# Compressed branch: position encodings as two more columns of the block products, sums by constant matrices, weight splits in another order

## Chip, cores and metric

One core of one Trainium2 chip runs the whole program. The time is device microseconds of one execution.

## The reference

Two stacks of two layers each over 256 tokens of 1024 numbers. The second layer of the first stack has an attention with three branches, and one of them, the compressed branch, is what the change is about. It takes the keys (and the values) of four groups, cuts each into 15 windows of 32 tokens with a stride of 16, adds a position table, and passes each window of 32 x 64 numbers through a small network:

```python
def _compress(t, pos_emb, w1, b1, w2, b2):
    B, G, S, hd = t.shape
    nc = (S - NSA_CMP_LEN) // NSA_CMP_STRIDE + 1
    idx = jnp.arange(nc)[:, None] * NSA_CMP_STRIDE + jnp.arange(NSA_CMP_LEN)[None, :]
    blocks = (t[:, :, idx] + pos_emb).reshape(B, G, nc, NSA_CMP_LEN * hd)
    return jax.nn.gelu(blocks @ w1 + b1) @ w2 + b2
```

The first product is linear, so it can be made of the windows and of the positions apart and added. The queries then attend to the 15 compressed keys per group, beside the selected and the windowed branch. All matrices are float32 in the reference.

## The kernel before, in words

Five engines run their own instruction lists, tied by semaphores. Weights stream through SP's DMA queue in pieces of 1 MB into six places `raw`. Each piece is split into two float32r parts in one of three places `parts`: ScalarE copies the high part (`split_to`, L913, the instruction at L923) and VectorE subtracts to get the low part (`split_to`, L2112, at L2119). TensorE multiplies `three` products per block (L1362, L1366). ScalarE may split piece k when TensorE has used piece k-3 (`used`), VectorE follows ScalarE (`hi_done`), TensorE waits for VectorE (`lo_done`), and SP loads a piece when the one six before it is split. Each engine's order of splits among its other work is written out by hand.

The stretch in question lies between the projection of layer 1 and its attention. The pieces of weights there are, in order: the last of the projection (48 columns, the gates), `cmp_k_w1`, `cmp_v_w1` (the first weights of the compression of keys and of values), and four of the output projection.

- `evac_proj` (L983 on ScalarE, L2139 on VectorE) takes the projection's groups out of PSUM. For the last group of layer 1, `n == 48`: TensorE makes the gates turned, ScalarE copies them (L991), TensorE turns them (L1751), ScalarE and VectorE take one half each (L997, L2165). VectorE splits pieces ahead of a group only for `n > 48`, and again behind every group. Head squares (L1015, ScalarE), head sums (L2173, VectorE), a root on POOL (L901, L903), and head norms (L2188, VectorE) follow one another; the sums of the last heads stand in VectorE's list behind that split and ahead of the gates' half.
- `compress_turn` and `compress_in` (L1433, L1017, L2390) lay the windows out in `windows`: 128 rows (two tokens x 64), and for each of 8 token pairs a row of 128 columns. The positions go into `posr` as high and low part, 2 columns for each of 16 token pairs.
- `compress` on TensorE (L1737): for keys and values, 16 matmuls of the windows (120 stationary columns: 15 windows x high and low part x 4 groups) by the high and low part of w1, accumulated over 16 token pairs in one half of a bank (L1746); 16 matmuls of the positions by the same weights (2 stationary columns, L1756). ScalarE copies both results (L1320, L1321). Then four float32 matmuls each add the parts up and transpose (two by a 0/1 table of 120 rows, L1763, two by a table of ones with 2 rows, L1765; each is two records in the trace). VectorE adds b1 (L2408), GELU follows (L2409 to L2413, tanh at L1323), the second product (L1771), key norm with a root on POOL, and the last step L2434. Between these, `heads(1, ...)` turns the heads (L1457), for which the head norms must be done.
- In VectorE's main list (L2849 to L2856) the order is: `evac_proj`, the split of the first piece of the output projection, head norms, gates, `compress`, `attention(1)`. In ScalarE's, the same piece is split behind `evac_proj`.
- In attention, the scores L1472 and L1479 on TensorE are followed by reductions (L2220) on VectorE, exponentials on ScalarE, and so on in a pipeline of 16 steps. Products with the output projection's first pieces are mixed in from step 7 on (`first_columns`).

Of the kernel before, what the change touches and what calls it, by code (L numbers as in the profile page):

```python
# [68 lines left out]
C_ID, C_TRI, C_I512, C_BIN, C_I4, C_VALID, C_COS, C_SIN, C_SEL, C_OVER, C_CAP, C_STEP, C_W = (  # L69
    0, 128, 256, 768, 801, 805, 806, 822, 838, 898, 931, 932, 933)  # L70

# [6 lines left out]
def build(nc, A, out):  # L78
    ctx = ExitStack()
    with ctx:  # L80
# [16 lines left out]
        xs = sb("xs", [P, NT, D])  # L97
        NBAND = 8
        with nc.sbuf_tensor("first_band", [P, NB], F32):
            with nc.sbuf_tensor("tokens", [P, NT * D], F32) as tokens:  # L100
                pass
            with nc.sbuf_tensor("xsp", [P, 2, NT * D], F32R) as xsp:
                pass
# [5 lines left out]
        qkv = sb("qkv", [P, 6144])  # L109
        with nc.sbuf_tensor("windows", [P, 2, 8, 16 * 2 * NG], F32R) as windows:  # L110
            pass
# [26 lines left out]
        cmpden = sb("cmpden", [P, 8])  # L138
        gates = sb("gates", [P, NT, 48])
        cmpk = sb("cmpk", [16, 2, NG, HD])  # L140
        tab = sb("tab", [1, 2 * JOBS + 1], I32)
        pb = [ctx.enter_context(nc.psum_tensor(f"pb{i}", [P, 512], F32)) for i in range(8)]
# [41 lines left out]
        def win_part(rows, kv, i, g):  # L184

            return view(windows[rows, kv, :, :], NG * i + g, [[1, 2], [2 * NG, 16], [16 * 2 * NG, 8]])

# [3 lines left out]

        NWIN = 2 * NG * NCMP
        hidw = sbuf_s[:, 0:2, :]
        gate_t = sbuf_s[0:48, 2, :]
        hidp = xw[0:2].rearrange("p k s -> p (k s)").rearrange("p (v c) -> p v c", v=2)
        posr = hidT[:, 0, 0, 0:64].rearrange("p (v i l) -> p v i l", v=2, i=2)

# [709 lines left out]
        def _(act):  # L907
# [75 lines left out]
            def evac_proj(layer, hi):  # L983
                seg = SEG[layer]
                for g in range(PJ_AT[layer], hi):
                    pieces, n, dst = PJ[g]
                    if layer == 1 and g == PJ_AT[1] + 4:
                        compress_in()
                    if n == 48:
                        act.wait_ge(used[seg], pieces[-1][0] + 1)  # L990
                        nc.scalar.activation(gate_t, pb[2][0:n, 0:S], ACT.Copy).then_inc(win_a, 1)  # L991
                    split_to(seg, pieces[-1][0] + 3)
                    act.wait_ge(pj_ready, g + 1)
                    act.wait_ge(rstd_done, ROOT_AT[("norm", N_PROJ[layer])])
                    d = qkv_t(0)[:, dst:dst + n] if layer < 2 else qkv2[:, 0, dst:dst + n]
                    x = pb[2][:, S:S + n] if n == 48 else pb[(2 * g) % 4][:, 0:n]
                    nc.scalar.activation(d, x, ACT.Copy, scale=rstd(N_PROJ[layer], 0)).then_inc(pj_a, 1)  # L997
                    if layer < 2 and g - PJ_AT[layer] in HEADS_AT[layer]:
                        if layer and g == PJ_AT[1] + 4:
                            split_to(0, CMPW[0] + 1)  # L1000
                        head_squares(layer, HEADS_AT[layer].index(g - PJ_AT[layer]), g + 1)
# [15 lines left out]
            def compress_in():  # L1017

                for b in range(4):
                    act.wait_ge(cT_ready, 1)  # L1020
                    kv, g = b // 2, 2 * (b % 2)
                    for odd, rows in enumerate((slice(0, HD), slice(HD, P))):
                        nc.scalar.activation(win_part(rows, kv, 0, g), win_rows(pb[4 + b], odd), ACT.Copy).then_inc(cT_rounded, 1)
                nc.scalar.activation(posr[:, :, 0, :], g2T[:, H_POS:HEAD_ROWS].rearrange("p (v l) -> p v l", v=2), ACT.Copy)\
                    .then_inc(cT_rounded, 1)

# [276 lines left out]
            for f in range(2):  # L1303
# [7 lines left out]
                if f == 0:  # L1311
# [6 lines left out]
                    for kv in range(2):  # L1318
                        act.wait_ge(used[0], CMPW[kv] + 1)
                        nc.scalar.activation(hidw[0:NWIN, kv, :], pb[kv][0:NWIN, 0:2 * P], ACT.Copy).then_inc(win_a, 1)  # L1320
                        nc.scalar.activation(hidp[:, kv, :], pb[2 + kv][0:2, 0:2 * P], ACT.Copy).then_inc(win_a, 1)  # L1321
                    act.wait_ge(gel_in, 1)
# [25 lines left out]
        def _(pe):  # L1348
# [388 lines left out]
            def compress():  # L1737
# [3 lines left out]
                for kv in range(2):  # L1741
# [3 lines left out]
                    for l in range(CMP_LEN // 2):  # L1745
                        mm(pb[kv][0:NWIN, 0:2 * P], windows[:, kv, l % 8, 2 * NG * (l // 8):2 * NG * (l // 8) + NWIN],  # L1746
                           w1[:, :, P * l:P * (l + 1)], start=(l == 0), stop=(l == CMP_LEN // 2 - 1))
                    if kv == 0:
# [3 lines left out]
                        ins.then_inc(pj_ready, 1)  # L1752
                        pe.wait_ge(pj_a, PJ_AT[2])
                        pe.wait_ge(pj_v, PJ_AT[2])
                    for l in range(CMP_LEN // 2):
                        ins = mm(pb[2 + kv][0:2, 0:2 * P], posr[:, kv, :, l], w1[:, :, P * l:P * (l + 1)],  # L1756
                                 start=(l == 0), stop=(l == CMP_LEN // 2 - 1))
                    ins.then_inc(used[0], 1)
                for kv in range(2):
                    pe.wait_ge(win_a, 2 * kv + 3)  # L1760
                    hid = pb[kv][:, 256:256 + NG * NCMP]
                    for i in range(2):
                        mm(hid, hidw[0:NWIN, kv, P * i:P * (i + 1)], cst[0:NWIN, C_SEL:C_SEL + NG * NCMP], start=(i == 0), stop=False)  # L1763
                    for i in range(2):
                        ins = mm(hid, hidp[:, kv, P * i:P * (i + 1)], ones[0:2, 0:NG * NCMP], start=False, stop=(i == 1))  # L1765
                    ins.then_inc(cmp_ready, 1)
# [314 lines left out]
        def _(dve):  # L2081
# [57 lines left out]
            def evac_proj(layer, hi):  # L2139
                seg = SEG[layer]  # L2140
                for g in range(PJ_AT[layer], hi):
# [5 lines left out]
                    if layer == 1 and g == PJ_AT[1] + 4:  # L2147
                        compress_in()
                    if n > 48:
                        split_to(seg, pieces[-1][0] + 3)  # L2150
                    for part in range((1, 2, 0, 0)[layer]):
# [238 lines left out]
            def compress_in():  # L2390
# [3 lines left out]
                for b in range(4):  # L2394
                    dve.wait_ge(cT_rounded, 2 * b + 2)
                    kv, g = b // 2, 2 * (b % 2)
                    for odd, rows in enumerate((slice(0, HD), slice(HD, P))):
                        v.tensor_tensor(win_part(rows, kv, 1, g), win_rows(pb[4 + b], odd), win_part(rows, kv, 0, g).bitcast(F32),
                                        ALU.subtract).then_inc(cT_done, 1)
                dve.wait_ge(cT_rounded, 9)  # L2400
                v.tensor_tensor(posr[:, :, 1, :], g2T[:, H_POS:HEAD_ROWS].rearrange("p (v l) -> p v l", v=2),
                                posr[:, :, 0, :].bitcast(F32), ALU.subtract).then_inc(cT_done, 1)

            def compress():
                x, y = cmph[:, :, 0, 0:60], cmph[:, :, 1, 0:60]
                for kv in range(2):
                    dve.wait_ge(cmp_ready, kv + 1)
                    link(v.tensor_scalar(x[:, kv], pb[kv][:, 256:316], gT[:, G_B1 + kv:G_B1 + kv + 1], None, ALU.add))  # L2408
                link(v.tensor_tensor(y, x, x, ALU.mult))  # L2409
# [435 lines left out]
            for f in range(2):  # L2845
# [4 lines left out]
                if f == 0:  # L2850
                    evac_proj(1, PJ_AT[2])
                    split_to(0, OPW[1][0][0] + 1)
                    head_norms(1, 1)
                    nsa_gates()
                    compress()
                    attention(1)  # L2856
            for l in range(2):
# [8 lines left out]
def shape_constants():  # L2866
# [13 lines left out]
    for w in range(NCMP):  # L2880
        for i in range(2):
            for g in range(NG):
                c[2 * NG * w + NG * i + g, C_SEL + NCMP * g + w] = 1.0
    c[:, C_VALID] = np.arange(P) >= CMP_LEN - 1
# [45 lines left out]
```

## Time and profile before

| | |
|---|---|
| time, median of 3 runs | 1872.38 us (1872.03 to 1877.14) |
| time of the profiled execution | 1876.49 us |
| its span | 1874.7 us |
| TensorE busy, matmuls | 95% of the span |
| VectorE, ScalarE, POOL busy | 45%, 38%, 6% |
| mean granted clock of TensorE | 0.99 |
| the stretch of the change | about 416 to 440 us of the span |

The profiler reads one execution. A matmul's busy time includes overlap with its neighbours, so a full TensorE in the table is not one at its peak; start times tell more. A timeline merges equal instructions that stand together, and the bracket behind a row says how long the engine stood idle before it and what ended that.

### The profile page before, as it was taken

The page shows a single profiled execution, that of the slowest core. Times are in us where ns is not written, and L with a number is a line of the kernel's source. Part 1 is how long each engine was busy: PE and PEld are TensorE (multiplying, and loading weights), DVE is VectorE, ACT ScalarE, POOL GpSimd, SP SyncE. Part 2 cuts the span into 40 slices and gives each one's busy share as a digit, 9 for nine tenths or more (in the row PEclk, how much of TensorE's full clock was granted, in tenths as well). Part 3 has the DMA queues.
Part 4 walks back from the last instruction along what each step waited for, and adds up shares of the span by engine and source line. Part 5 has one row for each costly group of instructions (what it writes and reads, how often), then busy time and mean ns, then how long its engine had stood idle before and what let it go on. Part 6 is the DMA issues. An engine that isn't in the chain of part 4 may idle for free.

```text
span 1874.7 us, 26258 instructions
## 1 busy us (share of the span) xinstructions
PE 1784.4 (95%) x10171; PEld 1142.2 (61%) x10171; DVE 847.4 (45%) x1532; ACT 705.3 (38%) x1205; POOL 105.6 (6%) x148
## 2 busy tenths in 40 slices
PE   8999999998999999999999898889999999988887
PEld 6779998886699997975334333334985334333333
DVE  4766556668765657874111111114785112111113
ACT  5554333656643335543222222223543222222223
POOL 3330000112200000010000000000010000000000
PEclk9999999998999999999999999999999999999999
DMA  9645555552256554558999999999648999999995
GB/s 319 205 155 189 180 180 179 165 184 79 94 166 200 180 180 135 180 224 368 428 428 427 427 421 425 429 428 370 198 171 368 425 427 428 427 426 424 428 429 226
DMA packets 130589, 549.37 MB, mean 293 GB/s; under 512 B 8030, under 2 KB 67768, under 8 KB 103480
## 3 DMA queue, kind: packets, MB, share of 16 engines
q1 hardware_dynamic: 127080, 539.53, 73.4%
q0 software_dynamic: 3088, 8.10, 1.4%
q8 instruction: 70, 1.15, 0.3%
q10 hardware_dynamic: 320, 0.34, 0.1%
q14 instruction: 31, 0.25, 0.0%
HBM read 546.83 MB, written 1.11 MB: 292 GB/s over the span
## 4 chain that ended last, share of the span: by engine, by line
PE 72%; DMA 20%; DVE 4%; ACT 1%; POOL 1%; issue 1%; SPq 0%; POOLq 0%; DVEq 0%; ACTq 0%
PE pb L1366 29%; DMA raw<-in_w_expert_down 16%; PE pb L1928 12%; PE pb L1955 10%; PE pb L1661 6%; DMA spare<-in_w_expert_gate 3%; PE pb L1936 2%; PE pb L1495 1%; PE pb L1472 1%; PE pb L1518 1%; PE pb L1595 1%; PE pb L1945 1%; POOL rms L903 1%; DVE parts L2119 1%; PE pb L1378 1%
## 5 line engine op out<-in xcount | busy, mean ns | idle before, releaser
L2119 DVE TENSOR_TENSOR parts<-raw,parts 128x2048 fp32r<-128x2048 f32 (+1 forms) x138 | 307.2, 2232 | 109.2 <-ACT parts L923 106.3
L923 ACT ACTIVATE parts<-raw 128x2048 fp32r<-128x2048 f32 (+1 forms) x138 | 256.5, 1867 | 210.5 <-PE pb L1366 154.1
L1366 PE MATMUL pb<-xT,parts 128*128 128x256 f32 (+1 forms) x2712 | 333.3, 283 | 0.0
L1366 PEld LDWEIGHTS pb<-xT,parts 128*128 128x128 f32 (+1 forms) x2712 | 329.2, 191 | 4.7 <-issue 2.9
L1928 PE MATMUL pb<-raw,xw 128*64 128x512 f32 x1360 | 319.5, 601 | 11.6 <-DMA raw<-in_w_expert_gate 11.6
L2739 DVE TENSOR_TENSOR qk<-qk,pb 128x256 f32<-128x256 f32 x126 | 53.1, 421 | 585.2 <-ACT qk L1235 585.0
L1366 PE MATMUL pb<-parts,xT 128*128 128x512 f32 (+1 forms) x1200 | 272.7, 386 | 3.0 <-DVE xT L2130 1.5
L1366 PEld LDWEIGHTS pb<-parts,xT 128*128 128x128 f32 x1200 | 218.4, 190 | 49.3 <-issue 4.4
L1230 ACT ACTIVATE qk<-pb 128x512 f32<-128x512 f32 x126 | 75.2, 597 | 302.8 <-PE pb L1928 302.8
L1928 PEld LDWEIGHTS pb<-raw,xw 128*64 128x64 f32 x1360 | 86.8, 136 | 153.7 <-issue 125.2
L1955 PE MATMUL pb<-raw,qk 128*64 128x512 f32 x624 | 142.8, 596 | 30.7 <-DMA raw<-in_w_expert_down 30.7
L1936 PEld LDWEIGHTS pb<-cst,qk 128*128 128x128 f32 x504 | 70.5, 209 | 97.3 <-issue 97.3
L1661 PE MATMUL pb<-parts,hidT 128*128 128x512 f32 x528 | 124.3, 391 | 3.1 <-DVE hidT L2356 3.1
L1955 PEld LDWEIGHTS pb<-raw,qk 128*64 128x64 f32 x624 | 47.1, 136 | 120.0 <-issue 119.7
L1928 PE MATMUL pb<-spare,xw 128*64 128x512 f32 x464 | 111.8, 614 | 4.8 <-DMA spare<-in_w_expert_gate 4.8
L1661 PEld LDWEIGHTS pb<-parts,hidT 128*128 128x128 f32 x528 | 97.7, 188 | 23.3 <-DVE hidT L2356 3.9
L1235 ACT ACTIVATE qk<-pb 128x256 f32<-128x256 f32 x126 | 48.3, 383 | 167.1 <-PE pb L1936 162.7
L1246 ACT ACTIVATE qk<-pb 128x512 f32<-128x512 f32 x63 | 37.6, 597 | 167.4 <-PE pb L1955 167.4
L1936 PE MATMUL pb<-cst,qk 128*128 128x128 f32 x504 | 93.5, 309 | 0.0
L2755 DVE COPY work<-pb 128x512 f32 x63 | 43.6, 692 | 62.1 <-PE pb L1945 62.1
L1955 PE MATMUL pb<-spare,qk 128*64 128x512 f32 x272 | 61.7, 594 | 4.6 <-DMA spare<-in_w_expert_down 4.6
L1928 PEld LDWEIGHTS pb<-spare,xw 128*64 128x64 f32 x464 | 30.0, 138 | 54.0 <-issue 45.9
(335 smaller groups left out, 1583.0 us busy)
## 6 DMA issues: line engine op xcount, KB each, us to landing
raw<-in_w_expert_gate SPq DMA_DIRECT2D x41, 2048.0 KB, 10.0
raw<-in_w_expert_up SPq DMA_DIRECT2D x37, 2048.0 KB, 10.8
raw<-in_w_expert_down SPq DMA_DIRECT2D x35, 2048.0 KB, 10.7
spare<-in_w_expert_down SPq DMA_DIRECT2D x16, 2048.0 KB, 15.9
spare<-in_w_expert_up SPq DMA_DIRECT2D x14, 2048.0 KB, 16.5
raw<-in_w_ffn_gate SPq DMA_DIRECT2D x22, 1024.0 KB, 5.3
raw<-in_w_ffn_up SPq DMA_DIRECT2D x22, 1024.0 KB, 5.3
raw<-in_w_ffn_down SPq DMA_DIRECT2D x22, 1024.0 KB, 4.9
```

What stands on the lines that cost most here:

```text
L923: nc.scalar.activation(parts[:, (SPL0[seg] + k) % SPL, 0, 0:kk * nn], raw[:, place, 0:kk * nn], ACT.Copy).then_inc(hi_done[seg], 1)
L1230: nc.scalar.activation(dst, pb[bank][:], ACT.Copy).then_inc(done[l], 1)
L1235: nc.scalar.activation(dst.rearrange("p (k s) -> p k s", k=4), pb[2 + m][:].rearrange("p (k i s) -> p k i s", k=4, i=2)[:, :, 0, :], ACT.C ...
L1246: nc.scalar.activation(ys, pb[4][:], ACT.Copy).then_inc(ys_done[l], 1)
L1366: ins = mm(out_ap, b if flip else a, a if flip else b, start=first and n == 0, stop=last and n == 2)
L1661: ins = mm(pb[2 * c + t][:], hidT[:, j, i, P * t:P * (t + 1)], w[p][:, j, 512 * c:512 * (c + 1)], start=(q == 1 and j == 0 and n == 0), st ...
L1928: ins = mm(pb[m][rows, :], xw[:, 4 * hf + k, :], w[:, k, :], start=(hf == 0 and k < 2), stop=(hf == 1 and k >= 2))
L1936: ins = nc.tensor.transpose(pb[2 + m][:, P * q:P * (q + 1)], view(src, q, [[DE // P, P]]), ident)
L1955: ins = mm(pb[4][W * c:W * (c + 1), :], ehj[:, 2 * hf + k, :], w[:, k, 512 * c:512 * (c + 1)], start=(hf == 0 and k == 0), stop=(hf == 1 a ...
L2119: v.tensor_tensor(two[:, 1, :], raw[:, place, 0:kk * nn], two[:, 0, :].bitcast(F32), ALU.subtract)\
L2739: v.tensor_tensor(d, d, pb[2 + m][:].rearrange("p (k i s) -> p k i s", k=4, i=2)[:, :, 1, :], ALU.add)\
L2755: v.tensor_copy(ysT2[:, :, :, bass.ds(s0, W)], pb[6][:].rearrange("p (q c s) -> p c q s", q=4, c=2))\
```

## The change

The position columns become part of `windows`: each row of 128 columns gets 4 more (`WCOL`), two ahead with the positions of the first 8 token pairs, two behind with those of the last 8. The block products of the first 8 token pairs are accumulated in one half of the bank with 122 stationary columns, those of the last 8 in the other half. The position products are left out. Two 0/1 tables of 122 rows, one for each half, then add up windows and positions at once: four float32 matmuls for keys and four for values, into another bank. ScalarE copies 122 x 512 numbers for each. `used` is raised right behind the block products, and the wait for the gates' halves stands behind both products.

In the order of splits: ScalarE splits `cmp_v_w1` ahead of the gates' copy; VectorE splits it ahead of the last group (for every n), which is also ahead of the head sums; and VectorE splits the first piece of the output projection behind `compress` instead of ahead of the head norms. A small table `tab` is given the same memory as `cmpk`.

```diff
@@ memory and views
+        WCOL = 16 * 2 * NG + 4
-        with nc.sbuf_tensor("windows", [P, 2, 8, 16 * 2 * NG], F32R) as windows:
+        with nc.sbuf_tensor("windows", [P, 2, 8, WCOL], F32R) as windows:
-            return view(windows[rows, kv, :, :], NG * i + g, [[1, 2], [2 * NG, 16], [16 * 2 * NG, 8]])
+            return view(windows[rows, kv, :, :], 2 + NG * i + g, [[1, 2], [2 * NG, 16], [WCOL, 8]])
-        NWIN = 2 * NG * NCMP
+        NWIN = 2 * NG * NCMP + 2
...
+        def pos_cols(i):
+
+            return view(windows[:, 0, :, :], i, [[8 * WCOL, 2], [WCOL - 2, 2], [WCOL, 8]])
@@ evac_proj, ScalarE
                     if n == 48:
+                        split_to(seg, pieces[-1][0] + 3)
                         act.wait_ge(used[seg], pieces[-1][0] + 1)
@@ main list, ScalarE
                         act.wait_ge(used[0], CMPW[kv] + 1)
-                        nc.scalar.activation(hidw[0:NWIN, kv, :], pb[kv][0:NWIN, 0:2 * P], ACT.Copy).then_inc(win_a, 1)
-                        nc.scalar.activation(hidp[:, kv, :], pb[2 + kv][0:2, 0:2 * P], ACT.Copy).then_inc(win_a, 1)
+                        nc.scalar.activation(hidw[0:NWIN, kv, :, :], pb[kv][0:NWIN, :].rearrange("p (a s) -> p a s", a=2),
+                                             ACT.Copy).then_inc(win_a, 1)
@@ compress, TensorE
                     for l in range(CMP_LEN // 2):
-                        mm(pb[kv][0:NWIN, 0:2 * P], windows[:, kv, l % 8, 2 * NG * (l // 8):2 * NG * (l // 8) + NWIN],
-                           w1[:, :, P * l:P * (l + 1)], start=(l == 0), stop=(l == CMP_LEN // 2 - 1))
+                        part, first = l // 8, (2 + 2 * NG) * (l // 8)
+                        ins = mm(pb[kv][0:NWIN, S * part:S * (part + 1)], windows[:, kv, l % 8, first:first + NWIN],
+                                 w1[:, :, P * l:P * (l + 1)], start=(l % 8 == 0), stop=(l % 8 == 7))
+                    ins.then_inc(used[0], 1)
                     if kv == 0:
...
-                        pe.wait_ge(pj_a, PJ_AT[2])
-                        pe.wait_ge(pj_v, PJ_AT[2])
-                    for l in range(CMP_LEN // 2):
-                        ins = mm(pb[2 + kv][0:2, 0:2 * P], posr[:, kv, :, l], w1[:, :, P * l:P * (l + 1)],
-                                 start=(l == 0), stop=(l == CMP_LEN // 2 - 1))
-                    ins.then_inc(used[0], 1)
+                pe.wait_ge(pj_a, PJ_AT[2])
+                pe.wait_ge(pj_v, PJ_AT[2])
                 for kv in range(2):
-                    pe.wait_ge(win_a, 2 * kv + 3)
-                    hid = pb[kv][:, 256:256 + NG * NCMP]
-                    for i in range(2):
-                        mm(hid, hidw[0:NWIN, kv, P * i:P * (i + 1)], cst[0:NWIN, C_SEL:C_SEL + NG * NCMP], start=(i == 0), stop=False)
-                    for i in range(2):
-                        ins = mm(hid, hidp[:, kv, P * i:P * (i + 1)], ones[0:2, 0:NG * NCMP], start=False, stop=(i == 1))
+                    pe.wait_ge(win_a, kv + 2)
+                    for n in range(4):
+                        part, i = n // 2, n % 2
+                        ins = mm(pb[2 + kv][:, 0:NG * NCMP], hidw[0:NWIN, kv, part, P * i:P * (i + 1)],
+                                 cst[0:NWIN, C_SEL + NG * NCMP * part:C_SEL + NG * NCMP * (part + 1)], start=(n == 0), stop=(n == 3))
@@ evac_proj, VectorE
-                    if n > 48:
-                        split_to(seg, pieces[-1][0] + 3)
+                    split_to(seg, pieces[-1][0] + 3)
@@ main list, VectorE
                     evac_proj(1, PJ_AT[2])
-                    split_to(0, OPW[1][0][0] + 1)
                     head_norms(1, 1)
                     nsa_gates()
                     compress()
+                    split_to(0, OPW[1][0][0] + 1)
                     attention(1)
```

## Rows read from the trace of the kernel before

**Rows 1.** The page: busy time (part 1) and the chain by engine (part 4).

```profile
span 1874.7 us, 26258 instructions
...
PE 72%; DMA 20%; DVE 4%; ACT 1%; POOL 1%; issue 1%; SPq 0%; POOLq 0%; DVEq 0%; ACTq 0%
```

**Rows 2.** Timeline of TensorE's matmuls, 418 to 430 us: start, busy us, line [idle before].

```profile
418.47 2.05 PE L1746 MATMUL pb<-parts,windows 128*120 128x256 f32 x16
420.45 0.32 PE L1751 MATMUL pb<-cst,work 48*128 48x48 f32 x2
421.22 2.00 PE L1756 MATMUL pb<-parts,hidT 128*2 128x256 f32 x16 [0.45 <-ACT qkv L997]
423.33 2.15 PE L1746 MATMUL pb<-parts,windows 128*120 128x256 f32 x16
425.32 2.03 PE L1756 MATMUL pb<-parts,hidT 128*2 128x256 f32 x16
427.18 0.55 PE L1763 MATMUL pb<-cst,work 120*128 120x60 f32 x4
...
429.41 1.97 PE L1457 MATMUL pb<-cst,qkv 128*128 128x128 f32 x16
```

**Rows 3.** Timeline of VectorE, 417 to 430 us.

```profile
417.43 1.28 DVE L2173 TENSOR_REDUCE rms<-xs 128x8 f32<-128x512 f32 x2 [0.75 <-ACT xs L1015]
420.81 0.27 DVE L2165 TENSOR_SCALAR qkv<-pb,rms 128x48 f32<-128x48 f32 x1 [2.10 <-PE pb L1751]
420.99 4.48 DVE L2119 TENSOR_TENSOR parts<-raw,parts 128x2048 fp32r<-128x2048 f32 x2
425.39 2.77 DVE L2188 TENSOR_TENSOR xs<-qkv,rms 128x256 f32<-128x256 f32 x8
...
428.59 0.28 DVE L2408 TENSOR_SCALAR work<-pb,gT 128x60 f32<-128x60 f32 x1
429.59 0.28 DVE L2408 TENSOR_SCALAR work<-pb,gT 128x60 f32<-128x60 f32 x1 [0.72 <-PE pb L1765]
```

**Rows 4.** Timeline of ScalarE, 416 to 424 us.

```profile
416.76 1.15 ACT L1015 ACTIVATE xs<-qkv 128x512 f32<-128x512 f32 x2 [2.87 <-DVE qkv L2165]
418.67 0.38 ACT L991 ACTIVATE work<-pb 48x256 f32<-48x256 f32 x1 [0.76 <-PE pb L1366]
418.95 1.90 ACT L923 ACTIVATE parts<-raw 128x2048 fp32r<-128x2048 f32 x1
...
423.25 0.39 ACT L1320 ACTIVATE work<-pb 120x256 f32<-120x256 f32 x1
```

**Rows 5.** The page, part 5: a wide copy out of PSUM on ScalarE, mean ns of one.

```profile
L1230 ACT ACTIVATE qk<-pb 128x512 f32<-128x512 f32 x126 | 75.2, 597 | 302.8 <-PE pb L1928 302.8
```

**Rows 6.** Timeline of POOL: the root of the last heads.

```profile
418.80 0.27 POOL L901 TENSOR_SCALAR rms<-rms 128x16 f32<-128x16 f32 x1 [19.36 <-DVE rms L2173]
419.14 2.93 POOL L903 TENSOR_TENSOR rms<-rms,mhalf 128x16 f32<-128x16 f32 x1
```

**Rows 7.** Timeline of VectorE, 437 to 440 us.

```profile
437.10 0.56 DVE L2434 TENSOR_SCALAR qkv<-pb,g2T 64x60 f32<-64x60 f32 x2
437.78 0.27 DVE L2296 MEMSET xs<- 128x256 f32 x1
439.07 0.29 DVE L2220 CUSTOM_DVE_ANT_0 work<-pb,work 128x128 f32<-128x128 f32 x1 [1.02 <-PE pb L1479]
```

**Rows 8.** Timeline of TensorE's matmuls, 446 to 465 us.

```profile
446.00 1.65 PE L1472 MATMUL pb<-qk 64*128 64x128 f32 x8
...
461.61 0.96 PE L1366 MATMUL pb<-parts,xT 128*128 128x512 f32 x3
...
464.54 0.93 PE L1472 MATMUL pb<-qk 64*128 64x128 f32 x8
```

**Rows 9.** Three windows: length, busy of PE, PEld, DVE, ACT, POOL, then PEclk, DMA share, GB/s.

```profile
430.00:437.00 7.00, 5.62 (x57) 4.63 (x55) 6.25 (x18) 5.56 (x11) 1.25 (x2) 1.00 0.15 46
437.30:447.50 10.20, 8.80 (x40) 6.04 (x40) 8.24 (x43) 8.12 (x31) 2.15 (x4) 0.50 0.00 1
448.00:460.00 12.00, 10.07 (x92) 6.93 (x87) 10.16 (x52) 8.18 (x33) 4.03 (x7) 1.00 0.19 68
```

More of the change, by code:

```diff
@@ L69 @@
 C_ID, C_TRI, C_I512, C_BIN, C_I4, C_VALID, C_COS, C_SIN, C_SEL, C_OVER, C_CAP, C_STEP, C_W = (
-    0, 128, 256, 768, 801, 805, 806, 822, 838, 898, 931, 932, 933)
+    0, 128, 256, 768, 801, 805, 806, 822, 838, 958, 991, 992, 993)
 def view(ap, off, dims):
@@ L139, in build @@
         gates = sb("gates", [P, NT, 48])
+        with nc.sbuf_tensor("tab", [1, 2 * JOBS + 1], I32) as tab:
+            pass
         cmpk = sb("cmpk", [16, 2, NG, HD])
-        tab = sb("tab", [1, 2 * JOBS + 1], I32)
         pb = [ctx.enter_context(nc.psum_tensor(f"pb{i}", [P, 512], F32)) for i in range(8)]
@@ L184, in win_part, with pos_rows @@
         def win_part(rows, kv, i, g):
-            return view(windows[rows, kv, :, :], NG * i + g, [[1, 2], [2 * NG, 16], [16 * 2 * NG, 8]])
+            return view(windows[rows, kv, :, :], 2 + NG * i + g, [[1, 2], [2 * NG, 16], [WCOL, 8]])
         def win_rows(b, odd):
             return view(b[0:HD, :], odd, [[S, 2], [CMP_STRIDE, 16], [2, 8]])
-        NWIN = 2 * NG * NCMP
-        hidw = sbuf_s[:, 0:2, :]
+        NWIN = 2 * NG * NCMP + 2
+        hidw = sbuf_s[:, :, :].rearrange("p (v a) s -> p v a s", v=2)
         gate_t = sbuf_s[0:48, 2, :]
-        hidp = xw[0:2].rearrange("p k s -> p (k s)").rearrange("p (v c) -> p v c", v=2)
-        posr = hidT[:, 0, 0, 0:64].rearrange("p (v i l) -> p v i l", v=2, i=2)
+        def pos_cols(i):
+            return view(windows[:, 0, :, :], i, [[8 * WCOL, 2], [WCOL - 2, 2], [WCOL, 8]])
+        def pos_rows():
+            return g2T[:, H_POS:HEAD_ROWS].rearrange("p (v a l) -> p v a l", v=2, a=2)
         kv2cols = 768
@@ L1023, in compress_in @@
                         nc.scalar.activation(win_part(rows, kv, 0, g), win_rows(pb[4 + b], odd), ACT.Copy).then_inc(cT_rounded, 1)
-                nc.scalar.activation(posr[:, :, 0, :], g2T[:, H_POS:HEAD_ROWS].rearrange("p (v l) -> p v l", v=2), ACT.Copy)\
-                    .then_inc(cT_rounded, 1)
+                nc.scalar.activation(pos_cols(0), pos_rows(), ACT.Copy).then_inc(cT_rounded, 1)
             def evac_heads(layer):
@@ L2400, in compress_in @@
                 dve.wait_ge(cT_rounded, 9)
-                v.tensor_tensor(posr[:, :, 1, :], g2T[:, H_POS:HEAD_ROWS].rearrange("p (v l) -> p v l", v=2),
-                                posr[:, :, 0, :].bitcast(F32), ALU.subtract).then_inc(cT_done, 1)
+                v.tensor_tensor(pos_cols(1), pos_rows(), pos_cols(0).bitcast(F32), ALU.subtract).then_inc(cT_done, 1)
             def compress():
@@ L2407, in compress @@
                     dve.wait_ge(cmp_ready, kv + 1)
-                    link(v.tensor_scalar(x[:, kv], pb[kv][:, 256:316], gT[:, G_B1 + kv:G_B1 + kv + 1], None, ALU.add))
+                    link(v.tensor_scalar(x[:, kv], pb[2 + kv][:, 0:NG * NCMP], gT[:, G_B1 + kv:G_B1 + kv + 1], None, ALU.add))
                 link(v.tensor_tensor(y, x, x, ALU.mult))
@@ L2882, in shape_constants @@
             for g in range(NG):
-                c[2 * NG * w + NG * i + g, C_SEL + NCMP * g + w] = 1.0
+                for part in range(2):
+                    c[2 - 2 * part + 2 * NG * w + NG * i + g, C_SEL + NG * NCMP * part + NCMP * g + w] = 1.0
+    c[0:2, C_SEL:C_SEL + NG * NCMP] = 1.0
+    c[2 * NG * NCMP:2 * NG * NCMP + 2, C_SEL + NG * NCMP:C_SEL + 2 * NG * NCMP] = 1.0
     c[:, C_VALID] = np.arange(P) >= CMP_LEN - 1
```

## The prediction
> **What bounds the kernel now.** I read the page first: one core, a span of 1874.7 us, and a chain that is mostly TensorE [rows 1]. The change touches one stretch of it, the compressed branch at the start of the attention of layer 1, so the rest is read only for what a shift there would do. The timeline of TensorE shows the stretch: from 418.47 it makes the key block products (L1746, 16 matmuls, 2.05 us), turns the gates (L1751), makes the key position products (L1756, 2.00 us), then for the values 2.15 and 2.03 us, then the sums by constant matrices (L1763 and L1765 in turn, from 427.18 on) and at 429.41 turns the heads (L1457) [rows 2]. The reader should see that TensorE is nearly full, with two short waits, 0.45 us for the gates and then for the values' weights. The timeline of VectorE shows the other half: after the 4.48 us of two weight splits come the head norms (L2188), the gates, and at 428.59 the first L2408, which finds its sums just ready; the second is 0.72 us of waiting behind [rows 3]. So two engines arrive here together. Taking work from one alone helps only as far as the other follows.
>
> **The change, part by part.** Durations come from one execution with a span of 1874.7 and a time of 1876.49 us. The three timed runs have their median at 1872.38, 4.1 lower, and reach 1877.14. The sum below is a difference, and I put it on the median.
>
> *Position products.* The 32 matmuls of L1756 go: 2.00 + 2.03 = 4.03 us of TensorE [rows 2]. The block products keep their number, with 122 stationary columns for 120, and are priced as now. The sums are eight matmuls instead of four with two rows and four with 120: the same count, so the 2.2 us from 427.18 to 429.41 stay [rows 2]. ScalarE's four copies become two of twice the width; a 256-wide one took 0.39 us [rows 4], a 512-wide one 597 ns [rows 5], so I take 0.6 each; two of those stand on the way to the sums, but both will be early (below). The copies and differences of positions stay one each. Cost of 60 more columns (30 KB) in the first load of the constants: nothing, since the projection of layer 0 covers it and does not read them. The moved table has no instruction.
>
> *The values' split moves ahead.* ScalarE now makes its high part right after the head squares, which end at 416.76 + 1.15 = 417.91 [rows 4]. It takes 1.90, so to 419.81, and the gates' copy, now at 418.67, runs at 419.85 to 420.23. TensorE needs that at 420.45, so the copy costs nothing, with 0.2 us of cover [rows 2, 4]. VectorE is the trouble: in its order the split now stands *ahead* of the head sums (L2173, 1.28 us at 417.43) [rows 3]. It waits for ScalarE until 419.9 and ends at 422.15; the sums end at 423.45, and the gates (L2165, 0.27) at 423.7. TensorE loses nothing by this: its value products start at 422.25 instead of 423.33 and end at 424.4. ScalarE, waiting for the same gates before its tanh, copies hidw from 424.2 and 424.8, and the sums end near 427.1 instead of 429.4.
>
> *But the root is late.* POOL starts the heads' root when the head sums are done: 418.80, then 2.93 us from 419.14, done at 422.07, 3.36 us behind the sums [rows 6]. In the kernel before, the two splits hid that. Now it ends at 423.45 + 3.36 = 426.8, and VectorE stands idle for 3 us. Head norms to the first L2408 are 428.59 - 425.39 = 3.20 us [rows 3], so L2408 comes at 426.9 + 3.2 = 430.1, and the second, whose sums are long there, 0.3 behind. That second one ended the wait at 429.59; it is now at 430.4: **+0.8 us**. The head turns on TensorE wait for the norms too: 429.7 for 429.41.
>
> One rule bears on this root. The split with two SBUF inputs started at 420.99 while POOL's power ran from 419.14 to 422.07 [rows 3, 6]; it did not wait. The Trainium skill, SBUF — State Buffer, "Who interferes with whom", says that VectorE with two SBUF inputs and GpSimd exclude each other for whole instructions. By that rule the old split had waited until 422.07 and the change, which parts the two, would gain 1.1 us more. This trace disagrees, so I take none of it.
>
> *The first output split moves behind the compression.* VectorE's 2.24 us (half of 4.48) leave the place ahead of the norms, where they are already replaced by the idle time above, and come between the last compression step (L2434, from 437.10 for 0.56) and the first score reduction (L2220, 439.07). There is idle cover of 1.02 us, a wait for TensorE's L1479 [rows 7]. So it costs 2.24 - 1.02 = **+1.2 us**. The bounds of this term are 0, if some later wait swallows it, and 2.24, if the cover is gone because L1479 is early. I take 1.2, the row's own gap. TensorE first uses that weight at 461.61 [rows 8], 20 us later. The loads queued on SP behind this split start 15 us later, but hold weights of the next feed-forward part, behind the whole attention: nothing.
>
> Sum: 0.8 + 1.2 = **+2.0 us**, no more than 0.11%. The 4 us of TensorE work removed are turned into waits. About 0.3%, 5.6 us, is what a measurement of this kernel can tell from no change.
>
> **The rivals.**
> *A, the gain lands.* If VectorE's new order cost nothing (sums and root hidden after all), TensorE would set the end: 427.1 for 429.4, -2.3, and +1.2 for the later split: 1871.3. If all 4.0 came through and the later split were covered, 1868.4. For it: TensorE is nearly full. Against it: L2408 followed the gates without a wait [rows 3], and the root's 3.36 us has no cover. This is no change by measurement.
> *B, slower by the clock.* Before, the clock of TensorE fell to 0.50 (1.2 GHz) for 437.3 to 447.5, after TensorE had stood idle for parts of the 7 us ahead, and was 1.00 (2.4 GHz) on both sides [rows 9]. The change makes a new hole, from about 427.1 to 429.7, behind short matmuls, and another of 1.4 us at 420.8. If the clock falls at this hole, the head turns run slow: eight L1472 took 1.65 us at the low level and 0.93 at the high [rows 8], 1.8 times, so each L1457 group of 1.97 us [rows 2] takes 3.5, two of them +3.0, of which VectorE's own work covers about 0.9: +2.1. If attention then also opens with 3.4 us more at the low level, with 0.72 for each such group and its like, +1.6. With the 2.0 of the order that is 5.7: 1878.1. It decides at one point: a granted clock of 0.5 in 430 to 434. For it: the new hole of 2.6 us is longer than all the idle time in the 7 us ahead of the old fall, 7.00 - 5.62 = 1.38 [rows 9]. Against: heads and second products are dense behind it, so the low stretch may be short, and attention's own low stretch may move or shrink instead of growing. The Trainium skill, Perfetto Trace Analysis, "Matmul Optimizations", says the engine's power follows its use, so that matmuls should come back to back; the trace agrees, with 0.50 at 437.3, and by it this rival would be the forecast, at 1878.1.
> *C, absorbed.* Attention is shared among three engines, and two late microseconds of VectorE may be caught up: 1872.4. Against it: VectorE was busy 8.24 of the 10.2 us behind the start [rows 9].
>
> **How the numbers follow.** Forecast 0.5, B 0.25, A 0.15, C 0.10. The time is 1872.38 + 2.0 = 1874.4. The range runs from the middle of A and the scatter of the runs below, 1869.5, to B and a little of that scatter above, 1880.0. Slower by over 0.3% means above 1878.0: half of B and some of the forecast with a high median, 0.15. Faster means below 1866.8, beyond all of A: 0.04 for what I don't see. Within: 0.81.
>
> **What would show it.** Right, in the changed profile: no matmuls with two stationary columns; VectorE idle for some 3 us twice, ahead of the values' split (for ScalarE) and ahead of L2188 (for POOL's root); the first L2408 at about 430.1 with no wait for TensorE; a 2.3 us split between the last compression step and the first reduction; that reduction at about 441.1 instead of 439.07; TensorE idle for 2.6 us ahead of the head turns. Wrong, if the head turns start before 428, if the reduction starts before 439, or if the clock falls at 430 and stays low through the first steps of attention (then B). If the reduction is late as said but the attention's end is not, C holds.

## The result and the profile after

The changed kernel takes 1.0025 of the time of the one before, 95% interval 1.0013 to 1.0037 (medians 1879.79 and 1874.63 us, nine runs each). Run once more in a later series it takes 1.0012, interval 1.0002 to 1.0021. So it is slower, by 2 to 5 us. Both ratios are below the 0.3% named in the prediction, though the first interval reaches 0.37%. The forecast was 2.0 us, a ratio of 1.0011.

The page of the changed kernel, span and part 1: 32 matmuls fewer, and a span 2.1 us longer.

```profile
span 1876.8 us, 26192 instructions
...
PE 1779.9 (95%) x10139; PEld 1140.3 (61%) x10139; DVE 847.2 (45%) x1532; ACT 705.2 (38%) x1203; POOL 105.7 (6%) x148
```

The stretch, in the changed kernel's timelines. In this execution everything from 100 us on is 3 us earlier than in the one before, since the clock did not fall in the attention of layer 0 (granted clock 1.00 for 92 to 100 us) as it had there (0.57 and 0.58 for 92 to 96 and 96 to 100). So I measure from the head squares on ScalarE, 416.76 before and 413.80 now.

```profile
413.80 1.15 ACT L1024 ACTIVATE xs<-qkv 128x512 f32<-128x512 f32 x2 [2.86 <-DVE qkv L2169]
```

VectorE:

```profile
416.80 2.29 DVE L2124 TENSOR_TENSOR parts<-raw,parts 128x2048 fp32r<-128x2048 f32 x1 [3.08 <-ACT parts L931]
419.00 1.27 DVE L2177 TENSOR_REDUCE rms<-xs 128x8 f32<-128x512 f32 x2
420.19 0.26 DVE L2169 TENSOR_SCALAR qkv<-pb,rms 128x48 f32<-128x48 f32 x1
423.67 2.77 DVE L2192 TENSOR_TENSOR xs<-qkv,rms 128x256 f32<-128x256 f32 x8 [3.22 <-POOL rms L911]
...
426.87 0.59 DVE L2411 TENSOR_SCALAR work<-pb,gT 128x60 f32<-128x60 f32 x2
...
435.13 0.56 DVE L2437 TENSOR_SCALAR qkv<-pb,g2T 64x60 f32<-64x60 f32 x2
435.72 2.29 DVE L2124 TENSOR_TENSOR parts<-raw,parts 128x2048 fp32r<-128x2048 f32 x1
438.01 0.27 DVE L2300 MEMSET xs<- 128x256 f32 x1
438.32 0.29 DVE L2224 CUSTOM_DVE_ANT_0 work<-pb,work 128x128 f32<-128x128 f32 x1
```

POOL, which now starts the root at 420.36 because the head sums are late:

```profile
420.36 0.27 POOL L909 TENSOR_SCALAR rms<-rms 128x16 f32<-128x16 f32 x1 [23.90 <-DVE rms L2177]
420.71 2.92 POOL L911 TENSOR_TENSOR rms<-rms,mhalf 128x16 f32<-128x16 f32 x1
```

TensorE:

```profile
419.14 2.14 PE L1755 MATMUL pb<-parts,windows 128*122 128x256 f32 x16 [1.34 <-DVE parts L2124]
421.55 1.97 PE L1769 MATMUL pb<-cst,work 122*128 122x60 f32 x16 [0.27 <-ACT work L1328]
426.50 3.38 PE L1465 MATMUL pb<-cst,qkv 128*128 128x128 f32 x16 [2.98 <-DVE xs L2192]
429.80 1.07 PE L1776 MATMUL pb<-w,work 128*15 128x64 f32 x16
```

The reader should see four things. VectorE waits twice for over 3 us. Where the first of these waits stands, it had made the head sums before and waited 2.10 us for the turned gates; where the second stands, it had split weights [rows 3]. Its last two additions (L2411) stand together, without the wait for TensorE that the second had. The split of 2.29 us fills the place of the old wait of 1.02 [rows 7] and pushes the first reduction out. And TensorE has a hole of 2.98 us ahead of the head turns, after which these take 3.38 us instead of 1.97 [rows 2].

From the squares to the first reduction it is 438.32 - 413.80 = 24.52 us, where it was 439.07 - 416.76 = 22.31 [rows 4, 7]: +2.2 us. The windows show the clock (columns as in [rows 9]):

```profile
421.00:426.00 5.00, 2.25 (x19) 1.94 (x17) 2.33 (x7) 0.92 (x2) 2.64 (x1) 1.00 0.56 191
426.00:429.00 3.00, 2.50 (x12) 2.50 (x13) 2.42 (x11) 0.60 (x3) 0.00 (x0) 0.50 0.00 0
...
436.20:446.40 10.20, 8.04 (x39) 5.25 (x38) 9.52 (x42) 7.44 (x31) 2.16 (x4) 0.50 0.33 105
```

The low stretch at the head turns is new; the one at the opening of the attention is as long as before.

### The profile page after: what moved, and what is told of

It reads as the page before. It is cut to its first block, busy times and chain, and to the rows that moved or that the text cites. A ratio compares the mean times of both kernels' runs of the same rounds, so it can differ in the third digit from the quotient of the medians.

```text
span 1876.8 us, 26192 instructions
## 1 busy us (share of the span) xinstructions
PE 1779.9 (95%) x10139; PEld 1140.3 (61%) x10139; DVE 847.2 (45%) x1532; ACT 705.2 (38%) x1203; POOL 105.7 (6%) x148
## 4 chain that ended last, share of the span: by engine, by line
PE 71%; DMA 20%; DVE 5%; ACT 1%; issue 1%; POOL 1%; SPq 0%; POOLq 0%; DVEq 0%; ACTq 0%
PE pb L1374 28%; DMA raw<-in_w_expert_down 17%; PE pb L1933 12%; PE pb L1960 10%; PE pb L1669 6%; DMA spare<-in_w_expert_gate 3%; PE pb L1941 2%; PE pb L1503 1%; PE pb L1526 1%; PE pb L1603 1%; PE pb L1480 1%; POOL rms L911 1%; PE pb L1950 1%; DVE parts L2124 1%; PE pb L1386 1%
```

## The experiments

Every timed comparison is with the kernel before on the same chip. Beside the ratio I use three numbers of each profiled execution: R, the time from the head squares to the first reduction of the attention; A, from the same point to the first addition to the residual behind the attention's output projection; and H, the length of the first group of head turns. R and A leave out what the clock does in other places. They come from one execution of each kernel.

| kernel | ratio (95%) | mean granted clock over the runs | R | A | H |
|---|---|---|---|---|---|
| before | | 0.9916 (99 runs) | 22.31 | 91.45 | 1.97 |
| changed | 1.0025 (1.0013 to 1.0037) | 0.9900 | 24.52 | 93.31 | 3.38 |
| changed, again | 1.0012 (1.0002 to 1.0021) | 0.9903 | 25.64 | 95.24 | 3.68 |
| products alone | 1.0013 (1.0003 to 1.0024) | 0.9893 | 21.77 | 91.83 | 3.12 |
| order alone | 1.0034 (1.0022 to 1.0046) | 0.9897 | 25.50 | 95.22 | 1.97 |
| output split back ahead | 1.0025 (1.0015 to 1.0036) | 0.9898 | 26.10 | 94.89 | 3.67 |
| holes filled | 1.0014 (1.0004 to 1.0024) | 0.9915 | 24.10 | 93.07 | 1.97 |
| holes filled, again | 1.0003 (0.9991 to 1.0015) | 0.9919 | 24.11 | 92.89 | 1.97 |
| products alone, filled | 1.0012 (1.0000 to 1.0024) | 0.9909 | 21.50 | 90.98 | 1.97 |
| sums first | 0.9993 (0.9981 to 1.0004) | 0.9912 | 20.09 | 89.25 | 1.92 |
| sums first, again | 0.9991 (0.9982 to 1.0000) | 0.9903 | 20.09 | 89.97 | 1.92 |
| and split in attention | 1.0007 (0.9997 to 1.0017) | 0.9906 | 18.41 | 89.97 | 1.92 |
| the same, filled | 0.9998 (0.9986 to 1.0010) | 0.9931 | 18.42 | 90.54 | 1.92 |
| sums first, filled | 0.9987 (0.9977 to 0.9997) | 0.9937 | 20.10 | 89.21 | 1.92 |

The kernel before was run again in each series. Its mean granted clock was 0.9917 beside products alone, order alone, the output split ahead and the first run of sums first; 0.9919 beside the split in attention (unfilled and filled), the first filled kernel and products alone filled; and 0.9913 beside the other four. Over these 99 runs of one kernel the time falls by about 1.5 us for each 0.001 of clock (a straight fit; 1.3 to 1.55 in the three series), and that takes up 77% of the variance of the time. I use this slope below for estimates of what a difference in clock is worth.

**Products alone.** The changed kernel with all splits as before.

```diff
-                        split_to(seg, pieces[-1][0] + 3)
                         act.wait_ge(used[seg], pieces[-1][0] + 1)
...
-                    split_to(seg, pieces[-1][0] + 3)
+                    if n > 48:
+                        split_to(seg, pieces[-1][0] + 3)
...
+                    split_to(0, OPW[1][0][0] + 1)
                     head_norms(1, 1)
```

> The merged products and the constant sums alone, all weight splits in the order of the kernel before. Theory (the order of the splits costs the time, the products alone are harmless): VectorE reaches its first addition of b1 as before, the second follows without the 0.72 us wait, and TensorE is idle for 2.3 us ahead of the values' products. The first reduction of the attention comes 0.7 us earlier behind the head squares than before, ratio 0.9996. Rival (the merged products or the wide copies cost something themselves): the additions come later than before and the ratio is that of the whole change, 1.0025.

The stretch did as the theory said: R is 0.54 us shorter, for an expected 0.7. The ratio did not: 1.0013 for 0.9996. TensorE's rows say where to look:

```profile
422.49 2.14 PE L1754 MATMUL pb<-parts,windows 128*122 128x256 f32 x16 [2.56 <-DVE parts L2123]
424.47 1.95 PE L1768 MATMUL pb<-cst,work 122*128 122x60 f32 x16
427.37 3.12 PE L1464 MATMUL pb<-cst,qkv 128*128 128x128 f32 x16 [0.95 <-DVE xs L2192]
```

The position products had stood where there is now a hole of 2.56 us, and the head turns run slow (granted clock 0.52 for 427.9 to 431.2, 1.00 for the 3.9 us ahead). The mean granted clock over the runs is the lowest of all, 0.9893. By the slope above, 0.0024 less than the kernel before of its series is worth about 3.5 us, an estimate; the mean of its times is 3.0 us longer. So the low clock is enough to explain the loss.

**Order alone.** The kernel before with the new order of splits (the three edits above, the other way round).

> The products of the kernel before, the weight splits in the new order. Theory (order): VectorE as in the changed kernel, first addition at 430.1 when put on the old time axis, first reduction 2.2 us later than before, ratio 1.001. TensorE's position products stand in what is now a hole, the hole ahead of the head turns is under 0.6 us, and the clock stays at 1.00 there. Rival (clock: the hole, and the low clock behind it, is what costs more than the 2 us): then this kernel is clearly faster than the whole change. If the whole ratio of 1.0025 comes again with no hole, the clock in this place has no part in it.

R is 3.2 us longer, not 2.2, and the ratio is the worst of all (six runs only, where the others have 11 or 12). The clock did as expected: TensorE has no hole ahead of the head turns, they take 1.97 us, and the granted clock is 1.00 from 420 to 432. So this kernel, slow without a low clock there, says that the order alone can cost more than the whole change; it does not say what the clock costs in the change. TensorE:

```profile
417.15 0.32 PE L1752 MATMUL pb<-cst,work 48*128 48x48 f32 x2
420.26 1.99 PE L1757 MATMUL pb<-parts,hidT 128*2 128x256 f32 x16 [2.79 <-DVE qkv L2165]
```

I had overlooked that the old key position products write the bank of the gates and wait for VectorE's half of them (L2165), which now stands behind the split and the sums. TensorE idles 2.79 us and then has all 4 us of position products still to make. The change avoids this by taking the products out and putting that wait behind both block products. So the parts are not a sum: the merged products make the new order bearable.

**The output piece's split back ahead of the norms.**

```diff
                     evac_proj(1, PJ_AT[2])
+                    split_to(0, OPW[1][0][0] + 1)
                     head_norms(1, 1)
                     nsa_gates()
                     compress()
-                    split_to(0, OPW[1][0][0] + 1)
                     attention(1)
```

> The changed kernel, with the split of the first output piece back ahead of the head norms. Theory: it fits into the 3.2 us in which VectorE waits for POOL's root, so the head norms start when they did in the changed kernel, and the wait of 1.0 us ahead of the first reduction is back. First reduction 1.2 us earlier than in the changed kernel, so 0.9 to 1.0 us later than before, ratio 1.0005 plus what the clock adds. Rival (the late split is hidden anyway): as the changed kernel.

Wrong: R is 26.10, where the theory had 1.2 us less than the changed kernel's 24.52, though VectorE had 3.2 us to spare. POOL, then VectorE:

```profile
423.10 2.41 POOL L909 TENSOR_SCALAR rms<-rms 128x16 f32<-128x16 f32 x1 [23.89 <-DVE rms L2177]
425.59 2.92 POOL L911 TENSOR_TENSOR rms<-rms,mhalf 128x16 f32<-128x16 f32 x1
```

```profile
423.10 2.28 DVE L2124 TENSOR_TENSOR parts<-raw,parts 128x2048 fp32r<-128x2048 f32 x1
428.55 2.77 DVE L2192 TENSOR_TENSOR xs<-qkv,rms 128x256 f32<-128x256 f32 x8 [3.17 <-POOL rms L911]
```

POOL's small first step takes 2.41 us instead of 0.27, while VectorE's split of 2.28 us runs. The root ends 2.1 us later, and so do the norms. The split was not hidden; it was put in front of POOL. The hole ahead of the head turns grew to 5.13 us, and both they (3.67) and the second products (1.89 for 1.07) ran at the low clock.

**Holes filled.** The changed kernel with idle matmuls, twice in two series.

```diff
                     s = CMPW[kv]
+                    if kv:
+                        spin(3)
                     pe.wait_ge(lo_done[0], s + 1)
...
                     ins.then_inc(cmp_ready, 1)
+                spin(6)
                 heads(1, 0, 8)
```

> The changed kernel with idle matmuls in its two holes: three float32 products of 128 x 256 ahead of the values' products and six ahead of the head turns, into a bank that nobody reads. Nothing else differs. Theory of the clock (the part of the loss above 2 us is the low clock that follows the holes): the head turns run in 1.97 us, the mean of the granted clock over the runs rises to that of the kernel before, and the ratio falls from 1.0025 to about 1.0011, what the order alone costs. Rival (the clock has no part): ratio stays 1.0025, or rises if the idle matmuls delay something.

> The changed kernel once more, to set beside the one with filled holes on this chip. Theory of the clock: ratio 1.0025 again and a mean granted clock of 0.990, below the 0.9915 of the filled one. Rival: the first ratio was scatter and this one is 1.0011, what the order alone costs.

> The changed kernel with idle matmuls in its two holes once more. Theory of the clock: ratio 1.0011 to 1.0014, and head turns of 1.97 us. Rival: as the changed kernel beside it.

TensorE and a window of the second filled one:

```profile
417.90 1.56 PE L1819 MATMUL pb<-cst,ones 128*128 128x256 f32 x6
419.32 2.15 PE L1757 MATMUL pb<-parts,windows 128*122 128x256 f32 x16
...
423.53 2.81 PE L1819 MATMUL pb<-cst,ones 128*128 128x256 f32 x12
426.68 1.97 PE L1465 MATMUL pb<-cst,qkv 128*128 128x128 f32 x16 [0.34 <-DVE xs L2195]
```

```profile
426.00:429.00 3.00, 2.31 (x18) 1.73 (x16) 2.42 (x10) 0.42 (x2) 0.00 (x0) 1.00 0.00 0
```

And the changed kernel beside it:

```profile
426.49 3.68 PE L1465 MATMUL pb<-cst,qkv 128*128 128x128 f32 x16 [2.99 <-DVE xs L2192]
430.09 1.89 PE L1776 MATMUL pb<-w,work 128*15 128x64 f32 x16
```

```profile
426.00:432.00 6.00, 5.51 (x33) 4.99 (x34) 4.09 (x14) 1.80 (x5) 0.00 (x0) 0.50 0.00 0
```

Work that computes nothing keeps the head turns at 1.97 us both times, and brings R to 24.10 and 24.11. That is what the order alone costs in the change: 1.8 us. Without the filling R was 24.52 and 25.64, depending on how long the low clock lasted. The ratios went down by 0.0011 (1.0025 and 1.0014, from different series) and by 0.0009 (1.0012 and 1.0003, side by side). Neither difference clears the intervals. And the changed kernel's second ratio, 1.0012, is what the rival expected (1.0011), not the 1.0025 of the theory, so how much of the first ratio was scatter is left open. What does agree is the granted clock, which went from 0.9900 and 0.9903 to 0.9915 and 0.9919, that of the kernel before, and the head turns in all four profiles.

**Products alone, filled** (five idle matmuls ahead of the values' products, two ahead of the head turns).

> The merged products with the old order of splits (0.7 us earlier in the stretch, but 1.0013 over its runs), with five idle matmuls in the 2.56 us hole ahead of the values' products and two ahead of the head turns. Theory of the clock: the position products that were taken out had run in idle time and had kept the clock up; with idle matmuls in their place the clock is as before and the 0.7 us shows: ratio 0.9997. Rival: 1.0013 again, and then something of the merged products costs time.

R is 21.50 and A 90.98, both better than before, and H is 1.97. But the ratio stayed at 1.0012, as the rival had it, its interval just reaching 1. The clock over the runs, 0.9909, is 0.0010 below that of the kernel before beside it, so it fell more often or for longer, in places that the one trace does not show. By the slope above that is about 1.5 us, an estimate, of the 2.9 us by which its mean time is longer. The rest, with a standard error of 1.0 us, is left open.

**Sums first.** The changed kernel with VectorE's head sums ahead of the values' split.

```diff
-                    split_to(seg, pieces[-1][0] + 3)
+                    if n > 48:
+                        split_to(seg, pieces[-1][0] + 3)
                     for part in range((1, 2, 0, 0)[layer]):
...
                     if n == 48:
+                        split_to(seg, pieces[-1][0] + 3)
                         dve.wait_ge(pj_ready, g + 1)
```

> The changed kernel, with one instruction order turned on VectorE: the last head sums ahead of the values' split. Theory: POOL's root then runs while VectorE waits for ScalarE and splits, so both waits of 3 us on VectorE shrink, the head norms start some 4.4 us earlier than in the changed kernel, TensorE's hole goes, and the second addition of b1 is bound by TensorE's sums at about 426.3 on the old axis, 3.3 us earlier than before. With 1.2 for the late split the first reduction is some 2.1 us earlier than before, ratio 0.999. Rival (VectorE's order does not set the end): no faster than the changed kernel, ratio 1.0025.

> The changed kernel with the last head sums ahead of the values' split, once more, to tell whether it beats the kernel before. Theory: 2.1 us earlier in the stretch, less 0.5 to 1 us for the clock: ratio 0.9992.

```profile
416.58 1.28 DVE L2179 TENSOR_REDUCE rms<-xs 128x8 f32<-128x512 f32 x2 [0.75 <-ACT xs L1024]
418.90 2.29 DVE L2124 TENSOR_TENSOR parts<-raw,parts 128x2048 fp32r<-128x2048 f32 x1 [1.05 <-ACT parts L931]
...
421.29 2.76 DVE L2194 TENSOR_TENSOR xs<-qkv,rms 128x256 f32<-128x256 f32 x8
...
425.29 0.28 DVE L2413 TENSOR_SCALAR work<-pb,gT 128x60 f32<-128x60 f32 x1 [0.53 <-PE pb L1769]
```

One exchange of two steps turns +2.2 into -2.2: R is 20.09 both times. The root runs beside the split, the norms start without a wait, and TensorE has no hole there. The ratios are 0.9993 and 0.9991; taken alone neither interval lies clear of 1. The expected start of the norms was right too: 421.29 - 415.91 = 5.4 us behind the squares, where the changed kernel has 9.9.

**The output piece's split in the attention**, at VectorE's fifth step of it, with the sums first.

> As the kernel with the head sums first, and the split of the first output piece moved on into the attention, behind its fifth step on VectorE. Theory: the 1.2 us that this split cost ahead of the first reduction go, and little of it comes back, since attention is shared; first reduction 3.3 us earlier than in the kernel before, ratio 0.9988. Rival (attention is bound by VectorE): the 2.3 us stand in the attention in full, ratio as in the last experiment, 0.9993, or above.

R is 18.41, so the gain at the start was there (3.9 us). It was given back. TensorE in the step behind the split:

```profile
456.69 0.87 PE L1503 MATMUL pb<-xs,qkv 128*64 128x256 f32 x8 [2.61 <-DVE xs L2285]
```

A is 89.97, no better than with the split ahead of the attention (89.25 and 89.97). From the first reduction to the first addition, A - R, it takes 71.56 us, where the two traces of sums first have 69.16 and 69.88: VectorE's 2.28 us cost 1.7 to 2.4 us there. The rival was right, and the ratio, 1.0007, is above both of sums first.

**Idle matmuls at the opening.** First with the split in the attention (three holes filled), then with the split ahead of it (four).

> Head sums first, the output piece's split in the attention, and idle matmuls in three holes: three ahead of the values' products, two behind the head turns, two behind the turns of the compressed keys. Theory: 3.3 us earlier in the stretch, and fewer runs with 10 us of low clock at the opening of the attention, some 1 to 3 us more: ratio 0.9975. Rival: the low clock at the opening comes from waits of the first attention step itself, which are not filled, and the ratio is as without idle matmuls, 0.9988.

> The kernel with the head sums first and the late split of the output piece where the change has it, with idle matmuls in four holes: three ahead of the values' products, two behind the head turns, two behind the turns of the compressed keys, four in the hole of 2.28 us ahead of the third attention step's scores. Theory: as with the head sums first, 2.1 us earlier, and the 10 us of low clock at the opening of the attention go or shrink, up to 3 us more: ratio 0.9975, mean granted clock over the runs 0.993. Rival: the idle matmuls delay what stands behind them, and the ratio stays at 0.9993.

```profile
431.52 0.93 PE L1480 MATMUL pb<-qk 64*128 64x128 f32 x8
432.38 1.99 PE L1822 MATMUL pb<-cst,ones 128*128 128x256 f32 x8
435.30 0.93 PE L1480 MATMUL pb<-qk 64*128 64x128 f32 x8 [0.93 <-DVE xs L2250]
```

```profile
424.00:438.50 14.50, 11.63 (x89) 8.81 (x89) 13.89 (x49) 11.36 (x31) 2.33 (x4) 1.00 0.23 73
438.80:442.20 3.40, 3.40 (x21) 2.04 (x21) 3.01 (x18) 2.31 (x10) 1.09 (x2) 0.51 0.00 0
```

The rows are of the second. The first missed its 0.9975 clearly, with 0.9998: two low stretches are left in its trace (0.52 for 440.5 to 444, 0.51 for 457.6 to 461), and A is 90.54, no better than unfilled. The second has the highest clock of all, 0.9937, and is the only kernel here whose interval lies below 1: 0.9987 (0.9977 to 0.9997), which is still short of the 0.9975 expected. It beats both kernels of this case, by about 2.4 us over the one before. The 10 us of low clock at the opening became 3.4, but that is not shown to be the reason: A is 89.21, and was 89.25 in the first trace of sums first, with a clock of 0.51 for the 10.20 us from 434.5. Nor are 0.9987 and the 0.9993 and 0.9991 of sums first told apart by their intervals. In its one trace the clock did not fall at 92 to 100 us either, where no idle matmul was added.

## Why the prediction was right, and where it fell short

*Position products.* They cost 4.03 us of TensorE and their removal gave nothing: right. They stood in time that TensorE would have waited through for the values' split; products alone shortened R by 0.54.

*The values' split and the late root, +0.8.* Right step by step. Behind the squares, the first L2411 comes at 426.87 - 413.80 = 13.07 us. The forecast was 430.1 - 416.76 = 13.3. The second, which decides, follows 0.3 us later, at 13.4 us; it was at 429.59 - 416.76 = 12.83, so the term measured 0.55 us for 0.8. The three waits stood where they were put.

*The output split, +1.2.* Right: the wait of 1.02 us is gone and 2.29 us stand in its place, 1.27. Together R was to be 441.1 - 416.76 = 24.3; it is 24.10 and 24.11 with the holes filled. Of the three places that I tried, this split is cheapest just there: ahead of the norms, in the changed order, it holds up POOL, and in the attention it costs most of its length. Sums first with this split ahead of the norms, where the kernel before has it at no cost to POOL, was not run.

*The sum, +2.0.* Against 4.7 us (0.25%) and 2.2 us (0.12%) measured in two series, it was right in sign, and low on the first. In absolute time there was luck: the measured 1879.79 lies 0.2 us inside the range, whose upper end came from rival B. Of the 5.4 us by which it exceeds the 1874.4 forecast, 2.25 are the kernel before itself, whose median went from 1872.38 with three runs to 1874.63 with nine. What is missing in the sum is the clock. I had put it up as rival B with a chance of 0.25, as another way to go, and left it out of the sum. It fell in the profiles of both series, at the place named. The size of B, 3.7 us on top, was too large: in the profiles it added 0.4 and 1.5 us to R (24.52 and 25.64 against 24.1), and 0.3 and 2.3 to A (93.31 and 95.24 against a mean of 92.98). B had counted two groups of head turns at the low level and a longer low stretch at the opening. The cost of one group, 3.5 us, was right (3.38, 3.68), but the second group took 1.97 and 2.11 us, and the stretch at the opening did not grow. So the likeliest case should have been the order's 1.8 us with a term of 0.3 to 2.3 for the clock.

*Rival A* fell: VectorE's order did set the end, as the sums-first kernel shows. *Rival C* fell in the main: A is longer by 1.9 us where R is longer by 2.2, and by 3.8 for 3.3 in the second trace; with the holes filled by 1.6 and 1.4 for 1.8. At most 0.4 us is caught up.

*The rule on the shared ports.* I took none of it because VectorE's split started at 420.99 in the middle of POOL's power. That reading still holds for that order. The other order, VectorE first, is what the output-split experiment ran into, and there POOL's step took 2.1 us longer. The Trainium skill, SBUF — State Buffer, "Who interferes with whom", says that a VectorE instruction with two SBUF inputs contends with a GpSimd instruction that reads SBUF, and that the order of issue decides which of them is blocked; this trace agrees for VectorE first. I had used the row of one order as evidence for both. The trace of the kernel before already had the other one, in layer 0. VectorE and POOL there:

```profile
56.97 2.29 DVE L2119 TENSOR_TENSOR parts<-raw,parts 128x2048 fp32r<-128x2048 f32 x1 [1.74 <-ACT parts L923]
69.28 4.54 DVE L2119 TENSOR_TENSOR parts<-raw,parts 128x2048 fp32r<-128x2048 f32 x2 [0.41 <-ACT parts L923]
```

```profile
56.84 5.46 POOL L903 TENSOR_TENSOR rms<-rms,mhalf 128x32 f32<-128x32 f32 x1
69.35 7.53 POOL L903 TENSOR_TENSOR rms<-rms,mhalf 128x32 f32<-128x32 f32 x1
```

The split that started 0.13 us after POOL's power held nothing up and was not held. The one that started 0.07 us ahead of the same power cost it 2.07 us.

Single executions of a series scatter by up to 10 us, and as the slope above shows, most of that goes with the clock, which falls in other places too. The same windows in the two kernels' router, far behind the change, before and after:

```profile
838.00:850.00 12.00, 11.98 (x101) 8.65 (x101) 9.42 (x43) 6.18 (x6) 0.00 (x0) 0.86 0.58 217
```

```profile
838.00:850.00 12.00, 11.94 (x66) 8.32 (x67) 8.35 (x37) 4.54 (x6) 0.00 (x0) 0.57 0.47 175
```

## What to carry to other kernels

Before taking work out of an engine, look at what it waits for next: work that stands inside a wait is free, and on TensorE it may hold the clock up for what follows, as the position products did here. When a step is moved ahead in one engine's list, ask which small step is now behind it and feeds a slow unit elsewhere; here 1.3 us of head sums started a root of 3.4 us, and turning the two steps round was worth 4.0 us (20.09 for 24.10 with the clock up in both). Where the effect is of the size of the scatter, compare distances between two fixed instructions in the traces as well as whole times.

## What the runs showed of the hardware

GpSimd's step on 16 columns took 0.27 us alone and 2.41 us when VectorE's subtraction of two 2048-wide SBUF operands had started at the same moment (423.10), ending within 0.15 us of it. Its power on 32 columns took 5.46 us, and 7.53 when such a subtraction had started 0.07 us ahead of it. The other way round, the subtraction started at 420.99 inside GpSimd's power of 2.93 us and was not held, nor was the power [rows 3, 6].

TensorE's granted clock was 0.50 for the head turns behind holes of 2.98, 2.99 and 5.13 us, and 1.00 where the hole of 2.98 us was filled with idle float32 matmuls; those cost 2.81 us for six and nothing on the path. The hole need not stand directly ahead: in products alone the clock was 0.52 for the head turns with 0.95 us idle ahead of them and 2.56 us idle 5 us before. In order alone a hole of 2.79 us was followed by 7.74 busy us in 8.00, and the clock stayed at 1.00.
